# Eight-core adaLN FFN and attention block: modulation columns as VectorE dots, later norms split towards ScalarE, last output in four pieces

**Profiler page.** One profiled execution on the slowest core, in us unless ns is written; L12 is line 12 of the kernel. 1 busy time (PEld: TensorE's weight loads), 2 busy tenths in 40 slices (PEclk: granted clock), 3 DMA queues, 4 the chain that ended last, 5 costly groups with the idle time before them and its releaser, 6 DMA issues.

```text
span 1543.2 us, 23259 instructions; the slowest of 8 cores (1537.7 to 1543.2 us)
## 1 busy us (share of the span) xinstructions
PE 1486.7 (96%) x8336; PEld 703.2 (46%) x8336; DVE 815.5 (53%) x1290; ACT 451.3 (29%) x630; POOL 119.4 (8%) x170
## 2 busy tenths in 40 slices
PE   2899999999999999999999999999999999999998
PEld 1344444444444444454564454444444444444443
DVE  2366344172272756678765568746453616162644
ACT  3470111101101036468855453523401010101010
POOL 1100100100001012200000000203000000000000
PEclk9999999999999999999999999999999999999999
DMA  9951433513515211430044363347132221211022
GB/s 204 243 102 28 76 69 55 99 25 69 96 28 102 48 41 38 123 60 15 1 93 86 56 130 63 69 82 116 28 55 53 44 42 16 47 28 28 1 110 109
DMA packets 24303, 107.13 MB, mean 69 GB/s; under 512 B 2816, under 2 KB 3072, under 8 KB 21760
## 3 DMA queue, kind: packets, MB, share of 16 engines
q0 software_dynamic: 21312, 75.67, 29.0%
q1 hardware_dynamic: 2880, 29.98, 5.6%
HBM read 168.71 MB, written 12.58 MB: 117 GB/s over the span
## 4 chain that ended last, share of the span: by engine, by line
PE 91%; DMA 3%; DVE 3%; issue 2%; ACT 1%; POOL 0%; DVEq 0%; ACTq 0%; POOLq 0%
PE ps L714 44%; PE ps L742 21%; PE ps L1081 7%; PE ps L887 4%; PE ps L1113 4%; PE ps L1094 3%; DMA arena<-w_ada 3%; PE ps L1027 2%; DVE arena L513 1%; PE ps L933 1%; PE ps L969 1%; PE ps L870 1%; DVE arena L519 1%; PE ps L563 1%; PE ps L609 1%
## 5 line engine op out<-in xcount | busy, mean ns | idle before, releaser
L714 PE MATMUL ps<-arena 128*128 128x512 bf16 x3152 | 694.4, 381 | 4.4 <-DVE arena L519 4.0
L507 ACT ACTIVATE arena<-ps 128x512 bf16<-128x512 f32 (+3 forms) x426 | 268.5, 652 | 946.3 <-PE ps L714 790.4
L714 PEld LDWEIGHTS ps<-arena 128*128 128x128 bf16 x3152 | 307.8, 98 | 376.3 <-issue 16.2
L519 DVE SCALAR_TENSOR_TENSOR arena<-ps,arena 128x512 f32<-128x512 f32 (+1 forms) x500 | 360.4, 748 | 73.6 <-ACT arena L507 22.6
L513 DVE TENSOR_TENSOR arena<-arena,ps 128x512 bf16<-128x512 bf16 x198 | 135.1, 687 | 486.8 <-PE ps L714 476.1
L742 PE MATMUL ps<-arena 128*128 128x512 bf16 x1584 | 345.0, 379 | 1.3 <-DVE arena L513 1.2
L742 PEld LDWEIGHTS ps<-arena 128*128 128x128 bf16 x1584 | 154.4, 98 | 188.3 <-issue 5.5
L513 DVE TENSOR_TENSOR arena<-arena 128x1024 f32<-128x1024 f32 (+8 forms) x228 | 173.6, 780 | 33.8 <-ACT arena L507 27.6
L1081 PE MATMUL ps<-arena 128*128 128x512 bf16 x512 | 116.3, 379 | 1.4 <-ACT arena L507 1.0
L507 ACT ACTIVATE arena<-arena 128x512 f32<-128x512 f32 (+2 forms) x86 | 89.3, 1053 | 35.2 <-DVE arena L519 20.8
L1081 PEld LDWEIGHTS ps<-arena 128*128 128x128 bf16 x512 | 49.1, 98 | 59.8 <-issue 2.4
(11 more groups left out here) (65 smaller groups left out, 516.6 us busy)
## 6 DMA issues: line engine op xcount, KB each, us to landing
arena<-w_ada POOLq DMA_DIRECT2D x36, 512.0 KB, 8.8
arena<-w_gate POOLq DMA_DIRECT2D x24, 512.0 KB, 8.5
arena<-w1i POOLq DMA_DIRECT2D x22, 512.0 KB, 6.5
arena<-w3i POOLq DMA_DIRECT2D x22, 512.0 KB, 5.3
arena<-x SPq DMA_DIRECT2D x5, 2048.0 KB, 15.5
outT<-arena SPq DMA_DIRECT2D x8, 1024.0 KB, 3.9
arena<-w1o POOLq DMA_DIRECT2D x10, 512.0 KB, 6.8
arena<-w_kqvu POOLq DMA_DIRECT2D x10, 512.0 KB, 7.6
```

The source lines that it names most:

```text
L507: return e.activation(out=o, in_=i, func=func, scale=scale)
L519: return e.scalar_tensor_tensor(out=out, in0=in0() if callable(in0) else in0, scalar=scalar, in1=in1() if callable(in1) else in1, op0=op0, ...
L714: ins = e.matmul(pst(t), lhsT=w[:, kt, :], rhs=hk(b, kt), start=(kt == 0), stop=(kt == 7))
```

**Old kernel.**

| | us |
|---|---|
| time, median of 3 (lowest, highest) | 1546.69 (1546.11, 1546.80) |
| the profiled execution's own time | 1544.76 |
| its span, slowest core (fastest core) | 1543.2 (1537.7) |
| TensorE busy | 1486.7 (96%) |
| VectorE busy | 815.5 (53%) |
| ScalarE busy | 451.3 (29%) |
| chain that ended last: TensorE, DMA, VectorE, issue, ScalarE | 91%, 3%, 3%, 2%, 1% |

**Computes.**

```python
cc = jax.nn.silu(c)                                   # c: (2, 1024), x: (2, 8192, 1024)
mod = (cc @ w_ada + b_ada).reshape(b, 9, 1024)        # w_ada: (1024, 9216)
sh1, sc1, gt1, sh2, sc2, gt2, sh3, sc3, gt3 = [mod[:, i, None, :] for i in range(9)]
h = rms_norm(x, g_ffn1) * (1 + sc1) + sh1
x = x + 0.5 * gt1 * swiglu(h, w_ffn1_in, w_ffn1_out)  # hidden width 2816
h = rms_norm(x, g_mix) * (1 + sc2) + sh2
x = x + gt2 * token_mix(h, ...)                       # chunk attention and pooling, gated, w_o
h = rms_norm(x, g_ffn2) * (1 + sc3) + sh3
x = x + 0.5 * gt3 * swiglu(h, w_ffn2_in, w_ffn2_out)
```

**Change tried.**

- Columns 24 to 71 of `mod` are no longer matmuls. The weights come transposed (one row of 1024 f32 for each feature, 512 KB for each column of 128 features) through the SyncE queue into two f32 buffers, and one VectorE scalar_tensor_tensor with an accumulated output forms each column against silu(c), held as a bf16 row on all partitions. They stand after three of every four units of FFN1 from unit 23 on. One add of the biases and the derived rows follow the last.
- In norms of the mixer and of FFN2, six of the eight scale-shifts are on ScalarE instead of three.
- The output of the last block goes out in pieces of 4, 2, 1 and 1 tiles of 256 KB instead of 4 and 4.
- The matmuls of `outp` wait for the gate row. Some costs and the whole of `RAMPS` have other numbers, so that the order in the mixer is another.

```diff
-RAMPS = {"v0a": (6.86, 12.16), "k0a": (10.15, 11.87), "k0b": (10.76, 11.77), "v0b": (12.6, 12.7),
+RAMPS = {"v0a": (43.33, 45.3), "k0a": (9.07, 10.24), "k0b": (10.4, 13.7), "v0b": (26.73, 28.78),
...
-    ada_d = din("w_ada", [36, 128, 2048])
+    ada_d = din("w_ada", [12, 128, 2048])
+    adat_d = din("w_adat", [48, 128, 1024])
+    crow_d = din("crow", [128, 1024])
...
+    ADS = [view(o_expb + 4096 * i, F32, (1024,)) for i in range(2)]
+    CCB = view(o_kq, BF16, (1024,))
+
+    def ada_dot(j, deps=()):
+        wt = ADS[j % 2]
+        S.op("sp", lambda e: e.dma_start(out=wt, in_=adat_d[j - 24]), writes=[wt], dma="d_ads%d" % (j % 2), nbytes=1 << 19,
+             deps=deps)
+        S.op("dve", lambda e: e.scalar_tensor_tensor(out=wt, in0=wt, scalar=1.0, in1=CCB, op0=ALU.mult, op1=ALU.mult,
+                                                     accum_out=MOD[:, j:j + 1]),
+             reads=[wt, CCB], writes=[wt, MOD[:, j:j + 1]], cost=1.22)
...
-                if kt in (1, 4, 7):
+                if kt in ((1, 4, 7) if sub == 0 else (0, 1, 3, 4, 6, 7)):
                     act(hk(b, kt), ti, AF.Identity, bias=s2, scale=s1, reads=[ti, sc, sh], writes=[hk(b, kt)], cost=0.8)
...
-        ada_next = [12] if first else [36]
+        ada_next = [24] if first else [72]
...
-            if ada_next[0] < 36 and n > 20 and n % 3 == 0:
-                c = ada_next[0]
-                ada_load(c, [uops[max(0, n - 7)]])
-                t = Tile()
-                ada_mm(c, t, c)
-                ada_out(t, c, 1)
+            if ada_next[0] < 72 and n > 22 and n % 4 != 0:
+                j = ada_next[0]
+                if j == 24:
+                    S.op("sp", lambda e: e.dma_start(out=ADS[1], in_=crow_d), writes=[ADS[1]], dma="d_ads1", nbytes=1 << 19,
+                         deps=[uops[10]])
+                    act(CCB, ADS[1], AF.Silu, reads=[ADS[1]], writes=[CCB], cost=1.0, tset=SILU)
+                ada_dot(j, [uops[max(0, n - 4)]])
                 ada_next[0] += 1
-                if ada_next[0] == 36:
+                if ada_next[0] == 72:
+                    lo, hi = 24, 72
+                    tt(MOD[:, lo:hi], MOD[:, lo:hi], CST[:, 8 + lo:8 + hi], ALU.add, [MOD[:, lo:hi], CST], [MOD[:, lo:hi]], 0.17)
                     for r in range(3, 9):
                         der(r)
...
-                S.op("pe", mm, reads=[w for w in wos] + [ACTB[:, jl, b, :] for jl in range(nk)], writes=[t],
+                S.op("pe", mm, reads=[w for w in wos] + [ACTB[:, jl, b, :] for jl in range(nk)] + [DER[:, 3 * sub + 2, :]], writes=[t],
                      cost=mmc(nk, 512))
...
-                            for n in range(0, 8, 4):
+                            for n, w in ((0, 4), (4, 2), (6, 1), (7, 1)) if b == blocks[-1] else ((0, 4), (4, 4)):
```

More of the change, by code:

```diff
@@ L624, in norm_apply @@
             rb = bass.AP(rs.tensor, rs.offset, [list(rs.ap[0]), [0, 2], [1, TB]])
-            tt(tb, xp, rb, ALU.mult, [xp, rs], [tb], 1.1)
+            tt(tb, xp, rb, ALU.mult, [xp, rs], [tb], 1.22)
             for kt in (2 * kp, 2 * kp + 1):
@@ L633, in norm_apply @@
                         out=hk(b, kt), in0=ti, scalar1=s1, scalar2=s2, op0=ALU.mult, op1=ALU.add),
-                        reads=[ti, sc, sh], writes=[hk(b, kt)], cost=0.49)
+                        reads=[ti, sc, sh], writes=[hk(b, kt)], cost=0.6)
     def norm_early(b):
@@ L805, in ffn @@
                         if not first:
-                            for n in range(0, 8, 4):
-                                S.op("sp", lambda e, n=n, b=b: e.dma_start(out=outT[b - 1][:, n:n + 4, :],
-                                                                           in_=XB[:, b - 1, n:n + 4, :]),
-                                     reads=[XB[:, b - 1, n:n + 4, :]], dma="d_st", nbytes=1 << 20,
+                            for n, w in ((0, 4), (4, 2), (6, 1), (7, 1)) if b == blocks[-1] else ((0, 4), (4, 4)):
+                                S.op("sp", lambda e, n=n, w=w, b=b: e.dma_start(out=outT[b - 1][:, n:n + w, :],
+                                                                                in_=XB[:, b - 1, n:n + w, :]),
+                                     reads=[XB[:, b - 1, n:n + w, :]], dma="d_st", nbytes=w << 18,
                                      deps=[RELOAD[b]] if b in RELOAD else ())
@@ L1040, in u_stage @@
                     lo = 2 * sh - 1
-                    tt(dst[:, lo:528], src[:, lo:528], src[:, lo - sh:528 - sh], ALU.add, [src], [dst], 0.62)
+                    tt(dst[:, lo:528], src[:, lo:528], src[:, lo - sh:528 - sh], ALU.add, [src], [dst], 0.7)
                     src = dst
                 mx = MIXED[:, gq, mb * TB:(mb + 1) * TB]
-                stt(mx, src[:, 16:528], 1.0 / (2 << gq), ub[:, 16:528], ALU.mult, ALU.subtract, [src, ub], [mx], 0.75)
+                stt(mx, src[:, 16:528], 1.0 / (2 << gq), ub[:, 16:528], ALU.mult, ALU.subtract, [src, ub], [mx], 0.8)
                 if pas == 0 and mb == 0:
@@ L1097, in gates @@
                         stt(sgs[k], sgs[k], 1.0, lambda ty=ty: pst(ty), ALU.add, ALU.mult, [ty, sgs[k]], [sgs[k]], 0.75)
-                    tt(MRG[:, n, ms], sgs[0], sgs[1], ALU.add, [sgs[0], sgs[1]], [MRG[:, n, ms]], 0.7)
+                    tt(MRG[:, n, ms], sgs[0], sgs[1], ALU.add, [sgs[0], sgs[1]], [MRG[:, n, ms]], 0.75)
     def oproj(pas, pr):
@@ L1240, in _prep @@
     shared = {
-        "w_ada": np.stack([_cols(w_ada, 256 * cc, 256) for cc in range(36)]),
+        "w_ada": np.stack([_cols(w_ada, 256 * cc, 256) for cc in range(12)]),
+        "w_adat": w_ada.T[3072:].reshape(48, 128, 1024),
         "w1i": ffn_in(f("w_ffn1_in")[0]),
@@ L1281, in _prep @@
         m["cst"] = cst
+        m["crow"] = np.ascontiguousarray(np.broadcast_to(c[b], (128, D)))
         in_maps.append(m)
```

**After the run.** Change in run time: -0.32%.

| | before | after |
|---|---|---|
| time, us | 1544.38 to 1546.80 | 1539.59 to 1542.62 |
| ratio of the times, 95% interval | | 0.9968 [0.9953, 0.9983] |
| span of the profiled execution, fastest to slowest core | 1537.7 to 1543.2 | 1529.4 to 1540.6 |

The change makes the kernel 0.32% faster: the mean of the four executions left is 1540.8 us, 4.9 us less than before; forecast were 10.7 us less.

A forecast was written before the change was run, and what follows sets the result against it. The prediction took TensorE to bound FFN1 without a break (busy 289.7 of 290 us). It summed 1546.7 - 9.1 (chunks) - 0.6 (stores) - 1 (mixer) = 1536.0 us, between 1530 and 1542.

The forecast's parts named there:

- 0.38 us each and 9.1 us in all: FFN1: one modulation chunk between 48-matmul pieces takes TensorE 0.38 us; removing 24 chunks gains 9.1 us.
- VectorE at some 70% stays off the path: FFN1: VectorE, busy 128.3 of 290 us before, takes on the dots, reaches some 70% and doesn't limit the kernel.
- The size of a dot: FFN1, VectorE: 1.2 us for a dot over 1024, 58 us for all 48.
- as many bytes as before: FFN1: the dots' weights are as many bytes read as before, at a DMA share of 0.36.
- 0.6 us from the split store: Kernel's end: smaller pieces of the last block's output bring only about 0.6 us; stores stay limited by bytes.
- 1 us gained, give or take 4: Mixer: balanced norms shorten VectorE's chains, the new order can win or lose as much; 1 us gained, give or take 4.
- The rival that the prediction named: Mixer's new order doubles 13.4 us TensorE idle, dots hold up products another 5 us: 1554 us; slower by over 0.2%: 0.04.

**Why the prediction was right in its direction and too large.**

**The main cause.** The kernel is faster because the matmuls of 48 modulation columns left TensorE in FFN1, where it had no idle time, and became dot products (dots) on VectorE. The stretch of FFN1 that held the 24 chunks shortened from 406.4 to 396.7 us on cores without a stall: 9.7 us, 0.40 us a chunk, where 0.38 us each and 9.1 us in all were forecast. With all of the change but this part the kernel took 1555 us, 0.73% more than before. In the trace before, the sixteen one-column matmuls of a chunk start 25 ns apart (0.54 us from the first start to the last end, each 0.16 us long):

```profile
279.81 0.54 PE L563 MATMUL ps<-arena 128*128 128x1 bf16 x16
```

The Trainium skill, on the page "TensorE: Matmul & The Clock Gate", section "Wait — 56ns, not 53.3ns?", says that matmuls never start closer than about 25 ns, however narrow. By it a chunk of 16 one-column matmuls would be 0.40 us, an estimate from the page's figure, and this row and the 0.40 us measured agree.

**The step that failed: "VectorE at some 70% stays off the path".** The prediction took the dots to be harmless because VectorE had time to spare. The size of a dot was right (1.225 us measured, 1.2 taken) and the share was even overstated: 58% over 110 to 400 us, and 47% among units (core 0, 250 to 295 us: 21.0 of 45.0 us). But a share says nothing of a wait inside a queue that keeps its order. VectorE came to a dot 3.4 us (median) after the issue of its load, about one unit (3.46 us), while loads took 3.1 to 10.3 us to land. VectorE stood still 41 to 66 us ahead of the dots on the eight cores, with finished products queued behind. The stretch took 396.7 to 396.9 us on two cores, but up to 402.6 us on others, the slowest core of the profiled execution (core 6) among them.

Core 6 thus gave back 5.9 of the 9.7 us. TensorE stood 3.3 us for products behind the dots; all but 1.7 us of the loss is put down to them. The 1.7 us come from a hole that the change also brings, 1.1 us on this core ahead of the first output tile, where TensorE now waits for the gate row; 3.4 us at half clock follow it, which do the work of 1.7:

```profile
131.00:134.40 3.40, 3.40 (x9) 1.18 (x8) 1.50 (x2) 0.00 (x0) 0.21 (x1) 0.50 1.04 169
```

With the dots moved behind their own unit's product, and the loads unchanged, the stretch took 396.7 to 398.4 us (the longer ones again with half clock after that hole), and the kernel 1534.0 us, 0.62% less than before. Without the loads the dots opened no hole among the units either, so it was not VectorE's added work. How much of the step from 0.32% to 0.62% is the stalls is less sure than the stretch itself: the intervals of the two ratios, 0.9968 [0.9953, 0.9983] and 0.9938 [0.9916, 0.9960], overlap, and the two kernels were timed in different sets of executions. In its profile core 6 also spent 38.9 us at 0.81 of the clock after the full change (some 7 us lost; the slowest core before spent 13.2 us), and no core did with the dots moved.

**A premise that was wrong and cost nothing that shows.** The prediction took the dots' weights to be as many bytes as before. They are twice as many, f32 for bf16: the hardware queue went from 29.98 to 55.67 MB, while the software queue lost 12.6 MB. With the dots moved the same bytes were read and the stretch was as short as 396.7 us, so they didn't bound it.

**The end: 0.6 us from the split store.** About right. The slowest core's last VectorE operation ended at 1536.94 us and the span at 1540.6, 3.7 us later, where before it was 4.2 us (1538.97 and 1543.2): 0.5 us. FFN2 with the end went from 464.3 to 463.3 us.

**The mixer: 1 us gained, give or take 4.** The net result fits (429.7 to 429.4 us), but by luck, as the reasoning behind it doesn't. It took the norm split and the new table as small terms of either sign. Taken out one at a time, each is large, and together they cancel: the dots alone, on the old table and split, made the untouched mixer 10.1 us longer, so that the kernel was 0.26% slower; the full change with the table of priorities put back had a mixer of 440.7 us, with the norm split put back 445.8 us, and everything but the dots one of 439.1 us. The order of the instructions comes from modelled times that reach back into FFN1, and the priorities fitted none of the other orders that were run. The new table is thus a repair without which the dots, in the full change, gain nothing in total. Whether a table made for the dots alone would do as well was not run. The rival that the prediction named, a new order in the mixer that doubles TensorE's idle time there, did not come about with the full change (10.6 us idle before and 11.9 after, core 5). With the table put back it was 16.3 us, and with the split put back 21.1 us, which is the doubling.

**Not in the sum.** FFN1's last group took 1.7 us more (111.8 to 113.5), and that goes with the norm split: with three scale-shifts on ScalarE instead of six it was 111.2 us on every core. And the output matmuls now wait for the gate row, which leaves one TensorE hole of 0.9 to 1.1 us ahead of the first output tile, where there was none of over 0.1 us before, and half clock after it on two of the eight cores.

By the mean of the eight cores in the two profiles, the terms are 6.9 us gained in FFN1 up to its fifth group, 1.7 lost in its last group, 0.3 gained in the mixer, 1.0 in FFN2 with the end, and 0.5 lost at the start: 6.0 us gained. The slowest core gained only 2.6 us there (1543.2 to 1540.6), as the stalls and the clock fell on it; the mean of the timed executions is 4.9 us.

**What to carry to other kernels.**

Off-loading from a full TensorE is worth the removed matmuls at their start-to-start distance; whether it arrives depends on where the new work stands in the other engine's order, so don't compare the engine's busy share with 100%, but the distance from a load's issue to its use with the landings in the trace. Here 3.4 us stood against landings of 3.8 us in the median and 10.3 at most, and VectorE waited 41 to 66 us; with 8.9 us in the median and never under 5.1 it waited 1 to 3 us, though some landings were still slower than that. In a kernel whose order is computed ahead from modelled times, measure an edit with its tuning redone and with it left alone: here a good edit was 0.26% slower by itself, and the rest, with its new table, was 0.73% slower without it. When the change lands short, cut every core's trace at the same events and look at which cores lost: the slowest one sets the time.

**What the runs showed of the hardware.**

- Half clock came with a hole. With the dots alone TensorE stood still for 5.25 us up to 661.46 us on core 0; the granted clock was 1.00 up to 658 us and 0.51 from 659 to 665.5 us, that is the lower level of 1.2 GHz. The two stretches on that core, before the hole and around it (length; busy times; the third column from the end is the granted clock):

```profile
622.00:658.00 36.00, 33.51 (x199) 19.42 (x200) 22.94 (x31) 16.81 (x20) 10.24 (x10) 1.00 0.71 173
659.00:665.50 6.50, 3.82 (x17) 2.70 (x19) 4.63 (x7) 4.51 (x8) 0.53 (x1) 0.51 0.49 83
```

  With the dots moved behind their units' products a hole of 0.9 to 1.1 us ahead of FFN1's first output tile was followed by half clock on three of eight cores, and there the same instructions took 398.4 us instead of 396.7.

- A third clock share, 0.81, comes in short stretches with TensorE busy nearly throughout. Core 6 after the full change shows it at three places between 650 and 1083 us, about 21 us in all, which at 0.81 cost it some 4 us, and at three more before 100 us:

```profile
1052.00:1059.00 7.00, 7.00 (x28) 2.91 (x27) 6.67 (x10) 4.50 (x6) 0.00 (x0) 0.81 1.04 159
1075.00:1082.00 7.00, 7.00 (x29) 2.91 (x27) 4.53 (x7) 5.93 (x6) 2.73 (x3) 0.82 1.02 149
```

  The page "TensorE: Matmul & The Clock Gate" of the Trainium skill, section "Seeing it yourself", tells of a limiter that holds a whole die at 13/16 of the clock while several of its cores run dense matmuls. The share agrees with these rows, the duration doesn't: all eight cores run dense matmuls for 1.5 ms, and most of it is at 1.00. Whether the change makes these stretches more frequent stays open. The profile before has 0 to 13.2 us of them on its cores and the one after 0 to 38.9 us, both on cores 4 to 7 alone. The four kernels with a part of the change left out or moved that were profiled on one chip have none on any core, and the two profiled on another chip have 4.9 to 60.5 us, so that it may lie with the chip as much as with the kernel.
